# Decoder layer on one core: gates of the first 256 tokens computed head by head during the query projection, and 56 pairs of expert row tiles in place of 52

## The chip, the cores and the metric

The kernel runs on one core of a Trainium2 chip. The metric is the device time of one execution in microseconds (us), lower is better. Engines are named as in the profile: PE is TensorE, DVE is VectorE, ACT is ScalarE, POOL is GpSimd and SP is SyncE, which here only issues DMA transfers.

## The reference

One decoding step of one layer of a hybrid model: a norm and a combined projection, two branches (a recurrent one and a retention one), their merge, and then a product-key expert layer ("PEER"). The change touches only the expert layer:

```python
def block(xb):
    q = (xb @ peer_wq).reshape(PEER_BLOCK, PEER_HEADS, 2, PEER_QDIM // 2)
    s = jnp.einsum('bhpd,hpnd->bhpn', q, peer_keys).astype(F32)
    sv, si = lax.top_k(s, PEER_TOPK)
    cand = sv[:, :, 0, :, None] + sv[:, :, 1, None, :]
    sc, flat = lax.top_k(cand.reshape(PEER_BLOCK, PEER_HEADS, PEER_TOPK * PEER_TOPK), PEER_TOPK)
    i1 = jnp.take_along_axis(si[:, :, 0], flat // PEER_TOPK, axis=-1)
    i2 = jnp.take_along_axis(si[:, :, 1], flat % PEER_TOPK, axis=-1)
    e = i1 * N_KEYS + i2
    gate = jax.nn.softmax(sc, axis=-1)
    h = jax.nn.gelu(jnp.einsum('bhkd,bd->bhk', peer_u[e], xb).astype(F32), approximate=False)
    return jnp.einsum('bhk,bhkd->bd', (gate * h).astype(xb.dtype), peer_v[e])
```

There are 576 tokens of width 2048 (512 of the prompt, 64 of the samples), 8 heads, 2 sets of 128 keys for each head, 16 picked of each, and 128 x 128 = 16,384 experts.

## The kernel before, in words

Nothing is gathered. The kernel computes all 16,384 experts for all tokens: `gelu(peer_u x)` for 128 row tiles of 128 experts each, multiplies by a dense table of gates (`gate_rows`, in HBM, zero but for the picked experts), and multiplies by `peer_v` in the next stage (`finish_stage`). Every float32 product is made of three passes over float32r parts (a high part cast by ACT, a low part by subtraction on DVE, the helper `low` at line 140).

`gates_stage` (line 1909) has these phases; each engine has its own program, in the order written, and semaphores tie them together.

- **Norm and query projection**, eight turns (`route`, one head each). In a turn PE multiplies the tokens by two weight tiles (x = 0, 1), 192 matmuls of 288 columns in the order x = 0 then x = 1, then forms the scores against 128 keys with 10 small matmuls. ACT copies the product out, casts the high parts of the next turn's two weights (`wh`) and copies the scores. DVE makes the low parts of the next turn's weights (`wl`) and then picks the top 16 of 128 for each of the five token tiles, for x = 0 and x = 1. All raw query weights after the first two pass through one buffer `w`: SP starts a transfer only when DVE has made the low part of the weight before it.
- **Plain row tiles** (`tile`): 96 matmuls each. In `segments`, four tiles make one turn of a loop of five, and beside each tile DVE does a quarter of the gates of one token tile (`early`, k = 0 to 3): sums of the two picks (`cand`, 256 for each head), top 16 of 256, the two indices by comparison with an iota and a sum, softmax (exp by ACT), and the cell of the dense table. Four more plain tiles follow while the sums of the pair phase are built: `PLAIN` = 24.
- **Pairs** of row tiles by a seven-product scheme of 2 x 2 blocks (`order`): 7 x 24 = 168 matmuls for two tiles, `PAIRED` = 52. The right-hand sums `t1` to `t4` are built once; one of them, `alone`, by three POOL operations.
- **Scatters**: POOL adds the gates to `gate_rows` by indirect DMA, one per token tile, head and pick: 5 x 8 x 16 = 640 of them. The first waits for the gates of token tile 0.
- **End**: SP loads the first group's hidden values and, when every scatter has landed, its gates. DVE and POOL multiply them (`weigh_first`), all engines meet at the end of the block, and the next stage begins.

These lines are what ties PE's turn i + 1 and SP's transfer to DVE's turn i, and the gates' first load to the scatters:

```python
                        if c == 0:
                            pe.wait_ge(v_s.sem, v_s.of(i, f"w{x}", 1))
...
                        sp.wait_ge(v_s.sem, v_s.of(i, "w1", 1) if x == 0 else v_s.of(i, "w0"))
                    sp.dma_start(w[:, :, :], a["w_q"][2 * i + 2 + x]).then_inc(wt, 16)
...
                if x == 3:
                    for n in range(NTT):
                        sp.wait_ge(scattered[n], 16 * SLOTS)
```

## Time and profile before

| | |
|---|---|
| three runs | 5709.43, 5717.18 (median), 5722.97 us |
| the profiled execution | 5710.7 us, span of its trace 5708.9 us, mean granted PE clock 0.992 |
| busy in the span | PE 5588.4 us (98%), DVE 3725.3 us (65%), ACT 2193.3 us (38%), POOL 1346.3 us (24%) |
| the stage changed | about 2507 to 4243 us of the span |

How to read it: a percentage of busy time says which engine has the least room over the whole program, not what a change in one phase costs. The views used below are the waits of one engine in a stretch, the timeline of one engine (each row: start in us from the span's start, duration in us, engine, line, instruction, and in square brackets how long the engine sat idle before it and on what), the table of stretches and the views of single lines.

### The profile page before, as it was taken

The page shows a single profiled execution, that of the slowest core. Times are in us where ns is not written, and L with a number is a line of the kernel's source. Part 1 is how long each engine was busy: PE and PEld are TensorE (multiplying, and loading weights), DVE is VectorE, ACT ScalarE, POOL GpSimd, SP SyncE. Part 2 cuts the span into 40 slices and gives each one's busy share as a digit, 9 for nine tenths or more (in the row PEclk, how much of TensorE's full clock was granted, in tenths as well). Part 3 has the DMA queues.
Part 4 walks back from the last instruction along what each step waited for, and adds up shares of the span by engine and source line. Part 5 has one row for each costly group of instructions (what it writes and reads, how often), then busy time and mean ns, then how long its engine had stood idle before and what let it go on. Part 6 is the DMA issues. An engine that isn't in the chain of part 4 may idle for free. (4 is left out here: it accounts for less than half of the span.)

```text
span 5708.9 us, 109194 instructions
## 1 busy us (share of the span) xinstructions
PE 5588.4 (98%) x47164; PEld 5436.5 (95%) x47164; DVE 3725.3 (65%) x4942; ACT 2193.3 (38%) x2763; POOL 1346.3 (24%) x872
## 2 busy tenths in 40 slices
PE   8999999999999999989999999999979999999999
PEld 7888889999999999989999999999979999999998
DVE  5565652323237633246888777777768999889898
ACT  3333332222223332122223333333435555655555
POOL 1000000000002200000377888888850000000000
PEclk9999999999999999999999999999989999999999
DMA  3111112323226753322245555555564343443432
GB/s 105 39 53 39 52 49 100 112 90 106 88 100 230 250 197 112 134 96 73 81 104 128 122 122 125 115 122 125 119 179 158 129 176 128 150 161 130 172 131 80
DMA packets 289086, 682.62 MB, mean 120 GB/s; under 512 B 108288, under 2 KB 123520, under 8 KB 265728
## 3 DMA queue, kind: packets, MB, share of 16 engines
q1 hardware_dynamic: 187376, 618.99, 32.0%
q0 software_dynamic: 94208, 38.09, 5.5%
q10 hardware_dynamic: 7056, 19.00, 0.9%
...
## 5 line engine op out<-in xcount | busy, mean ns | idle before, releaser
L2318 POOL DMA_INDIRECT gate_rows<-ah_shares,ah_cells x640 | 1186.5, 1854 | 253.8 <-issue 198.5
L2709 PE MATMUL ps<-va_h_high,va_v_high 128*128 128x288 f32 x3584 | 1056.5, 295 | 30.6 <-DVE va_h_low L140 26.7
L2711 PE MATMUL ps<-va_h_high,va_v_low 128*128 128x288 f32 x3584 | 1057.8, 295 | 0.0
L2710 PE MATMUL ps<-va_h_low,va_v_high 128*128 128x288 f32 x3584 | 1056.8, 295 | 0.0
L2709 PEld LDWEIGHTS ps<-va_h_high,va_v_high 128*128 128x128 f32 x3584 | 673.6, 188 | 31.4 <-DVE va_v_low L140 26.9
L2711 PEld LDWEIGHTS ps<-va_h_high,va_v_low 128*128 128x128 f32 x3584 | 673.6, 188 | 0.0
L2710 PEld LDWEIGHTS ps<-va_h_low,va_v_high 128*128 128x128 f32 x3584 | 673.6, 188 | 0.0
L140 DVE TENSOR_TENSOR ah_ul<-ah_u,ah_uh 128x1024 fp32r<-128x1024 f32 (+1 forms) x336 | 442.1, 1316 | 322.0 <-ACT ah_uh L2255 281.9
L2255 ACT CAST ah_uh<-ah_u 128x1024 fp32r<-128x1024 f32 x312 | 327.4, 1050 | 491.8 <-PE ps L2195 485.2
L140 DVE TENSOR_TENSOR rwkv_wl<-ret_w,rwkv_wh 128x2048 fp32r<-128x2048 f32 (+1 forms) x137 | 258.5, 1887 | 379.0 <-ACT rwkv_wh L1270 312.6
L2194 PE MATMUL ps<-hn_low,ah_uh 128*128 128x288 f32 x1664 | 492.4, 296 | 0.0
L2195 PE MATMUL ps<-hn_high,ah_ul 128*128 128x288 f32 x1664 | 491.7, 295 | 0.0
L2193 PE MATMUL ps<-hn_high,ah_uh 128*128 128x288 f32 x1664 | 488.2, 293 | 0.1
L1165 PE MATMUL ps<-rwkv_hn_high,rwkv_wh 128*128 128x288 f32 x1632 | 480.6, 310 | 0.7 <-PEq L225 0.7
L1166 PE MATMUL ps<-hn_low,rwkv_wh 128*128 128x288 f32 x1632 | 456.7, 295 | 0.0
L2193 PE MATMUL ps<-ah_tsum,ah_uh 128*128 128x288 f32 x1248 | 368.6, 295 | 0.0
L2194 PE MATMUL ps<-ah_tsum,ah_uh 128*128 128x288 f32 x1248 | 368.5, 295 | 0.0
L2195 PE MATMUL ps<-ah_tsum,ah_ul 128*128 128x288 f32 x1248 | 366.9, 294 | 0.0
L1169 PE MATMUL ps<-rwkv_hn_high,rwkv_wl 128*128 128x288 f32 x1632 | 348.9, 294 | 0.0
L140 DVE TENSOR_TENSOR va_v_low<-va_v,va_v_high 128x1024 fp32r<-128x1024 f32 x256 | 301.9, 1221 | 38.2 <-ACT va_v_high L2750 35.4
L1165 PEld LDWEIGHTS ps<-rwkv_hn_high,rwkv_wh 128*128 128x128 f32 x1632 | 308.7, 189 | 13.6 <-issue 11.5
L642 PE MATMUL ps<-rwkv_hn_high,rwkv_wh 128*128 128x288 f32 (+1 forms) x992 | 302.5, 320 | 19.0 <-DVE hn_low L140 11.3
...
## 6 DMA issues: line engine op xcount, KB each, us to landing
...
va_v<-peer_v SPq DMA_DIRECT2D x96, 1024.0 KB, 7.3
ret_w<-w_ret SPq DMA_DIRECT2D x46, 1024.0 KB, 4.9
gate_rows<-mo_zeros POOLq DMA_DIRECT2D x128, 288.0 KB, 3.7
h_kept<-ah_h SPq DMA_DIRECT2D x128, 288.0 KB, 2.3
...
ah_v<-peer_v SPq DMA_DIRECT2D x30, 1024.0 KB, 5.0
```

The costliest lines, as they stand in the source:

```text
L140: return dve.tensor_tensor(out, whole, high.bitcast(F32), ALU.subtract)
L1165: pe.matmul(z[:, h, :], w, K.high[:, c, t], start=(c == 0), stop=False)
L1166: pe.matmul(z[:, h, :], w, K.low[:, c, t], start=False, stop=False)
L1169: last = pe.matmul(z[:, h, :], v, K.high[:, c, t], start=False, stop=(c == DC - 1))
L2193: pe.matmul(bank(j), ph[:, c, :], bh[:, c, :], start=(c == 0), stop=False)
L2194: pe.matmul(bank(j), ph[:, c, :], bl[:, c, :], start=False, stop=False)
L2195: last = pe.matmul(bank(j), pl[:, c, :], bh[:, c, :], start=False, stop=(c == KH - 1))
L2255: act.copy(ring(uh, j), source).then_inc(split, 1)
L2318: pool.indirect_dma_start(cell, bass.IndirectOffsetOnAxis(ap=cells[0:m, n, k:k + 1], axis=0), shares[0:m, n, k:k + 1], None, compute_op=AL ...
L2709: pe.matmul(z, ah[:, r, f], th[:, q, r, :], start=begin, stop=False, skip_group_check=True)
L2710: pe.matmul(z, ah[:, r, f], tl[:, q, r, :], start=False, stop=False, skip_group_check=True)
L2711: done = pe.matmul(z, al[r][:, f], th[:, q, r, :], start=False, stop=r == R - 1, skip_group_check=True)
```

## The change

The two token tiles 0 and 1 (256 tokens; `SOON = 2`) get their gates inside the query projection. At the end of its turn for head i, DVE does `combine(i)` for the two tiles, and in the next turn, behind the low parts of the weights, `share(i - 1)`; ACT's exponential for it stands behind its casts of the weights. The remaining three token tiles keep their place beside plain row tiles, so that loop has three turns in place of five, and `PLAIN` becomes 16 and `PAIRED` 56. POOL scatters heads 0 to 3 of the two tiles as soon as each head's gates are there, then builds `alone`, then scatters the rest. The diff without most of the new buffers:

```diff
@@ -1909,7 +1909,8 @@
 def gates_stage(nc, K, a, slots):
 
     top_v, top_i = K.top
-    EARLY = 4 * NTT
+    SOON = 2
+    EARLY = 4 * (NTT - SOON)
     PLAIN = EARLY + 4
     PAIRED = (ROWS - PLAIN) // 2
     SLOTS = PH * TOPK
@@ -1956,6 +1957,22 @@
+        r_cand, base = over("r_cand", [P, SOON, TOPK * TOPK], slots_at)
+        r_eq, base = over("r_eq", [P, SOON, TOPK * TOPK], base)
+        r_cells, base = over("r_cells", [P, SOON, SLOTS], base, U32)
...
@@ -2022,11 +2039,12 @@
 
         def segments(eng, tile, early, late=1):
 
-            if late:
+            if late == 1:
                 tile(0, 0, True)
-            with eng.Fori(0, NTT) as i:
+            late = min(late, 1)
+            with eng.Fori(SOON, NTT) as i:
                 for k in range(4):
-                    tile(4 * i + k + late, (k + late) % 2, True)
+                    tile(4 * i + k + late - 4 * SOON, (k + late) % 2, True)
                     early(i, k)
@@ -2037,6 +2055,9 @@
             sp.dma_start(w[:, :, :], a["w_q"][0]).then_inc(wt, 16)
             sp.dma_start(keys[:, :, :], a["keys"]).then_inc(keyed, 16)
             sp.dma_start(w1[:, :, :], a["w_q"][1]).then_inc(w1_in, 16)
+            sp.dma_start(r_few[:, :], a["c_iota"][:, 0:TOPK]).then_inc(consts, 16)
+            for n in range(SOON):
+                sp.dma_start(r_token[:, n:n + 1], a["c_iota"][0:1, :].rearrange("o p -> p o")).then_inc(consts, 16)
@@ -2215,6 +2236,12 @@
+            def soon_exp(turns):
+                act.wait_ge(diff, turns)
+                act.activation(r_gate[:, :, :], r_gate[:, :, :], ACT.Exp).then_inc(exped, 1)
+
+                if i is not first_turn:
+                    soon_exp(i)
                 for x in range(2):
                     act.wait_ge(pe_s.sem, pe_s.of(i, f"s{x}"))
                     act.wait_ge(v_s.sem, v_s.of(i, str(x), 1))
                     act.copy(sc[:, x, 0:4, :], K.ps[:, 4 + 2 * x, :].rearrange("p (n k) -> p n k", n=4))
                     act.copy(sc[0:TS, x, 4, :], K.ps[0:TS, 5 + 2 * x, 0:NK]).then_inc(a_s.step(f"s{x}"), 1)
-            every_turn(act, PH, route)
+            route(first_turn, False)
+            with act.Fori(1, PH - 1) as i:
+                route(i, False)
+            route(PH - 1, True)
 
             def early(i, k):
                 if k == 2:
-                    act.wait_ge(diff, i + 1)
+                    act.wait_ge(diff, PH + i - SOON + 1)
                     act.activation(ids[:, 2, :, :], ids[:, 2, :, :], ACT.Exp).then_inc(exped, 1)
-            segments(act, tile, early)
+            tile(0, 0, True)
+            soon_exp(PH)
+            segments(act, tile, early, 2)
@@ -2262,6 +2296,8 @@
             tile(PLAIN - 3, 1, True)
             chain_high(2, t2)
             act.wait_ge(lone, 1)
+            for n in range(SOON):
+                act.wait_ge(scattered[n], 16 * TOPK * PH // 2)
             act.copy(t3[0], alone[:, :, :]).then_inc(t_high, 1)
             tile(PLAIN - 2, 0, False)
@@ -2303,30 +2339,34 @@
         @block.gpsimd
         def _(pool):
             pool.memset(sc[:, :, NTT - 1, :], 0.0).then_inc(zeroed, 1)
-            pool.wait_ge(v_s.sem, v_s.of(PH - 1, "1"))
-            pool.tensor_tensor(alone[:, :, :], b22[0].bitcast(F32), b12[0].bitcast(F32), ALU.subtract)
-            pool.drain()
-            pool.tensor_tensor(alone[:, :, :], alone[:, :, :], b22[1].bitcast(F32), ALU.add)
-            pool.drain()
-            pool.tensor_tensor(alone[:, :, :], alone[:, :, :], b12[1].bitcast(F32), ALU.subtract).then_inc(lone, 1)
-
-            def scatter(n, h):
+            def lone_sum():
+                pool.wait_ge(v_s.sem, v_s.of(PH - 1, "1"))
+                pool.tensor_tensor(alone[:, :, :], b22[0].bitcast(F32), b12[0].bitcast(F32), ALU.subtract)
+                pool.drain()
+                pool.tensor_tensor(alone[:, :, :], alone[:, :, :], b22[1].bitcast(F32), ALU.add)
+                pool.drain()
+                pool.tensor_tensor(alone[:, :, :], alone[:, :, :], b12[1].bitcast(F32), ALU.subtract).then_inc(lone, 1)
+
+            def scatter(n, h, source):
                 m = P if n < NTT - 1 else TS
                 if h:
                     pool.wait_ge(scattered[n], 16 * TOPK * h)
                 for k in range(TOPK * h, TOPK * h + TOPK):
-                    pool.indirect_dma_start(cell, bass.IndirectOffsetOnAxis(ap=cells[0:m, n, k:k + 1], axis=0),
+                    pool.indirect_dma_start(cell, bass.IndirectOffsetOnAxis(ap=source[0:m, n, k:k + 1], axis=0),
                                             shares[0:m, n, k:k + 1], None, compute_op=ALU.add)\
                         .then_inc(scattered[n], 16)
 
-            pool.wait_ge(ided, 1)
             for h in range(PH):
-                scatter(0, h)
-            for n in (1, 3):
-                pool.wait_ge(ided, n + 2)
+                pool.wait_ge(ided, h + 1 if h < PH // 2 else PH + 1)
+                if h == PH // 2:
+                    lone_sum()
+                for n in range(SOON):
+                    scatter(n, h, r_cells if h < PH // 2 else cells)
+            for tiles in ((2, 3), (4,)):
+                pool.wait_ge(ided, PH + tiles[-1])
                 for h in range(PH):
-                    scatter(n, h)
-                    scatter(n + 1, h)
+                    for n in tiles:
+                        scatter(n, h, cells)
             weigh_first(pool, 0)
         @block.vector
@@ -2353,6 +2393,67 @@
+            first_turn = 0
+            dve.wait_ge(consts, 16 + 16 * SOON)
+            dve.tensor_scalar(r_token[:, 1:2], r_token[:, 1:2], float(P), None, ALU.add)
+
+            def combine(i):
+
+                grid = [P, SOON, TOPK, TOPK]
+                dve.tensor_tensor(r_cand[:, :, :].rearrange("p n (x y) -> p n x y", x=TOPK),
+                                  r_val[:, 0, :, :].unsqueeze(3).broadcast_to(grid),
+                                  r_val[:, 1, :, :].unsqueeze(2).broadcast_to(grid), ALU.add)
+                dve.drain()
+                for n in range(SOON):
+                    dve.max(r_best[:, n, 0:8], r_cand[:, n, :])
+                dve.drain()
+                for n in range(SOON):
+                    dve.max_index(r_flat[:, n, 0:8], r_best[:, n, 0:8], r_cand[:, n, :])
+                    dve.match_replace(r_eq[:, n, :], r_best[:, n, 0:8], r_cand[:, n, :], LEAST)
+                dve.drain()
+                for n in range(SOON):
+                    dve.max(r_best[:, n, 8:16], r_eq[:, n, :])
+                dve.drain()
+                for n in range(SOON):
+                    dve.max_index(r_flat[:, n, 8:16], r_best[:, n, 8:16], r_eq[:, n, :])
+                dve.tensor_tensor(r_gate[:, :, :], r_best[:, :, :], r_best[:, :, 0:1].broadcast_to([P, SOON, TOPK]),
+                                  ALU.subtract).then_inc(diff, 1)
+                dve.drain()
+                dve.tensor_scalar(r_pos[:, 0, :, :], r_flat[:, :, :], 4, None, ALU.logical_shift_right)
+                dve.tensor_scalar(r_pos[:, 1, :, :], r_flat[:, :, :], 15, None, ALU.bitwise_and)
+                dve.drain()
+                dve.tensor_copy(r_posf[:, :, :, :], r_pos[:, :, :, :])
+                dve.drain()
+                e = r_eq[:, :, :].rearrange("p n (x y) -> p n x y", x=TOPK)
+                for x in range(2):
+                    dve.tensor_tensor(e, r_posf[:, x, :, :].unsqueeze(3).broadcast_to(grid),
+                                      r_few[:, :].unsqueeze(1).unsqueeze(1).broadcast_to(grid), ALU.is_equal)
+                    dve.drain()
+                    dve.tensor_tensor(e, e, r_idx[:, x, :, :].unsqueeze(2).broadcast_to(grid), ALU.mult)
+                    dve.drain()
+                    dve.tensor_reduce(r_ids[:, x, :, :], e, AX.X, ALU.add)
+                    dve.drain()
+                dve.scalar_tensor_tensor(out=r_ids[:, 0, :, :], in0=r_ids[:, 0, :, :], scalar=float(NK),
+                                         in1=r_ids[:, 1, :, :], op0=ALU.mult, op1=ALU.add)
+                dve.drain()
+                dve.scalar_tensor_tensor(out=r_cell[:, :, :], in0=r_ids[:, 0, :, :], scalar=float(T),
+                                         in1=r_token[:, 0:SOON].unsqueeze(2).broadcast_to([P, SOON, TOPK]),
+                                         op0=ALU.mult, op1=ALU.add)
+                dve.drain()
+                dve.tensor_copy(r_cells[:, :, :].rearrange("p n (h k) -> p n h k", h=PH)[:, :, i, :], r_cell[:, :, :])
+                dve.drain()
+
+            def share(i):
+
+                dve.wait_ge(exped, i + 1)
+                dve.tensor_reduce(r_total[:, 0:SOON], r_gate[:, :, :], AX.X, ALU.add)
+                dve.drain()
+                dve.reciprocal(r_total[:, 0:SOON], r_total[:, 0:SOON])
+                dve.drain()
+                dve.tensor_tensor(shares[:, 0:SOON, :].rearrange("p n (h k) -> p n h k", h=PH)[:, :, i, :], r_gate[:, :, :],
+                                  r_total[:, 0:SOON].unsqueeze(2).broadcast_to([P, SOON, TOPK]), ALU.mult).then_inc(ided, 1)
+                dve.drain()
+
             def route(i, last):
                 for x in range(2):
                     if last:
@@ -2362,6 +2463,8 @@
                     else:
                         dve.wait_ge(a_s.sem, a_s.of(i, f"w{x}"))
                         low(dve, wl[:, x, :, :], w[:, :, :], wh[:, x, :, :]).then_inc(v_s.step(f"w{x}"), 1)
+                if i is not first_turn:
+                    share(i - 1)
                 for x in range(2):
                     dve.drain()
                     dve.wait_ge(a_s.sem, a_s.of(i, f"s{x}"))
@@ -2380,10 +2483,20 @@
                         dve.max_index(idx[:, n, 8:16], val[:, n, 8:16], s2[:, n, :])
                     dve.drain()
                     dve.tensor_copy(top_v[:, :, 2 * i + x, :], val[:, :, :])
+                    dve.tensor_copy(r_val[:, x, :, :], val[:, 0:SOON, :])
+                    dve.tensor_copy(r_idx[:, x, :, :], idx[:, 0:SOON, :])
                     dve.tensor_copy(top_i[:, :, 2 * i + x, :], idx[:, :, :]).then_inc(v_s.step(str(x)), 1)
                     dve.drain()
-            every_turn(dve, PH, route)
-            dve.wait_ge(consts, 32)
+                combine(i)
+            route(first_turn, False)
+            with dve.Fori(1, PH - 1) as i:
+                route(i, False)
+            route(PH - 1, True)
+            share(PH - 1)
+            dve.tensor_copy(cells[:, 0:SOON, SLOTS // 2:SLOTS], r_cells[:, :, SLOTS // 2:SLOTS]).then_inc(ided, 1)
+            dve.wait_ge(consts, 16 + 16 * SOON + 32)
+            dve.tensor_scalar(token[:, :], token[:, :], float(P * SOON), None, ALU.add)
+            dve.drain()
```

What this does on DVE: the following rows are a piece of VectorE's order after the change, the end of a turn of the query projection (`ah_r_` names are the new buffers for two token tiles). Before, the loop's branch stood right behind the copy to `top_i`.

```order
L2483 MAX_INDEX ah_idx<-ah_val,ah_s_27843 128x8 x5
L2485 ISA
L2485 COPY top_v<-ah_val 128x5x16
L2486 COPY ah_r_val<-ah_val 128x32
L2487 CAST ah_r_idx<-ah_idx 128x32
L2488 REGISTER_ALU
L2488 COPY top_i<-ah_idx 128x5x16
L2403 TENSOR_TENSOR ah_r_cand<-ah_r_val 128x512
L2408 MAX ah_r_best<-ah_r_cand 128x8 x2
L2411 MAX_INDEX ah_r_flat<-ah_r_best,ah_r_cand 128x8
L2412 MATCH_REPLACE ah_r_eq<-ah_r_best,ah_r_cand 128x256
```

Eighteen more rows of the new buffers follow before the branch, so a turn ends later on DVE by the whole of `combine`. At the head of the turn after it, the order on DVE is now this, from the two low parts to the first pick:

```order
L140 TENSOR_TENSOR ah_ul<-ah_u,ah_uh 128x2048 x2
L2449 TENSOR_REDUCE ah_r_total<-ah_r_gate 128x2
L2451 RECIPROCAL ah_r_total<-ah_r_total 128x2
L2453 TENSOR_TENSOR ah_shares<-ah_r_gate,ah_r_total 128x2x16
L2473 MAX ah_val<-ah_sc 128x8 x5
```

These are the rows of the last turn, where the low parts are those of the first two expert tiles; the three rows of `share` stand between them and the picks. On GpSimd the whole stage stood like this before:

```order
L2303 UNCONDITIONAL_BRANCH
L2305 MEMSET ah_sc 128x2x128
L2307 TENSOR_TENSOR ah_alone<-hn_high 128x2304
L2309 TENSOR_TENSOR ah_alone<-ah_alone,hn_low 128x2304
L2311 TENSOR_TENSOR ah_alone<-ah_alone,hn_low 128x2304
L2318 DMA gate_rows<-ah_shares,ah_cells 9437184x1 x640
L2300 TENSOR_TENSOR ah_hidden<-ah_hidden,ah_gate 128x4x288 x2
```

and after the change like this:

```order
L2339 UNCONDITIONAL_BRANCH
L2341 MEMSET ah_sc 128x2x128
L2355 DMA gate_rows<-ah_shares,ah_r_cells 9437184x1 x128
L2344 TENSOR_TENSOR ah_alone<-hn_high 128x2304
L2346 TENSOR_TENSOR ah_alone<-ah_alone,hn_low 128x2304
L2348 TENSOR_TENSOR ah_alone<-ah_alone,hn_low 128x2304
L2355 DMA gate_rows<-ah_shares,ah_cells 9437184x1 x512
L2336 TENSOR_TENSOR ah_hidden<-ah_hidden,ah_gate 128x4x288 x2
```

The three sums of `alone` moved behind the first 128 scatters.

## Rows read from the trace of the kernel before

**Rows 1.** TensorE's waits, 2480 to 2780 us (total, times, longest)

```profile
PE ps L2150 <- DVE hn_low L140: 10.5, 2, 8.9
```

**Rows 2.** TensorE's waits, 2780 to 4300 us

```profile
PE ps L2709 <- DVE va_h_low L140: 26.7, 1, 26.7
...
PE ps L2127 <- DVE ah_ul L140: 5.2, 1, 5.2
```

**Rows 3.** Timeline of VectorE in the query projection (start, duration, instruction, [idle before])

```profile
2574.80 2.29 DVE L140 TENSOR_TENSOR ah_wl<-ah_w,ah_wh 128x2048 fp32r<-128x2048 f32 x1 [0.60 <-issue]
...
2610.96 2.29 DVE L140 TENSOR_TENSOR ah_wl<-ah_w,ah_wh 128x2048 fp32r<-128x2048 f32 x1 [6.90 <-ACT ah_wh L2228]
...
2628.44 2.29 DVE L140 TENSOR_TENSOR ah_wl<-ah_w,ah_wh 128x2048 fp32r<-128x2048 f32 x1 [0.55 <-issue]
...
2637.63 2.29 DVE L140 TENSOR_TENSOR ah_wl<-ah_w,ah_wh 128x2048 fp32r<-128x2048 f32 x1 [6.89 <-ACT ah_wh L2228]
```

**Rows 4.** Timeline of ScalarE in the query projection

```profile
2605.61 0.64 ACT L2221 COPY ah_qt<-ps 128x576 f32<-128x576 f32 x1 [10.36 <-PE ps L2154]
...
2634.11 0.64 ACT L2221 COPY ah_qt<-ps 128x576 f32<-128x576 f32 x1 [10.36 <-PE ps L2154]
```

**Rows 5.** DMA issues, 2560 to 2760 us (count, KB each, landing)

```profile
ah_w<-w_q SPq DMA_DIRECT2D x12, 1024.0 KB, 4.8
```

**Rows 6.** DMA issues, 2830 to 3020 us

```profile
ah_u<-peer_u SPq DMA_DIRECT2D x15, 1024.0 KB, 6.2
```

**Rows 7.** Timeline of VectorE in the gates of one token tile

```profile
2826.49 2.29 DVE L2397 TENSOR_TENSOR ah_cand<-top_v 128x2048 f32 x1
...
2828.85 2.71 DVE L2402 MAX8 ah_best<-ah_cand 128x8 f32<-128x256 f32 x8
...
2831.64 0.09 DVE L2405 MATCH_VALUE_LOAD ah_flat<-ah_best,ah_cand 128x8 f32 x1
...
2838.18 2.29 DVE L140 TENSOR_TENSOR ah_ul<-ah_u,ah_uh 128x2048 fp32r<-128x2048 f32 x1
...
2843.17 0.09 DVE L2413 MATCH_VALUE_LOAD ah_flat<-ah_best,ah_cand 128x8 f32 x1
...
2846.35 0.27 DVE L2414 TENSOR_TENSOR ah_ids<-ah_best 128x128 f32<-128x128 f32 x1
...
2846.71 0.29 DVE L2417 TENSOR_SCALAR ah_pos<-ah_flat 128x128 uint32<-128x128 uint32 x1
...
2850.16 2.29 DVE L2425 TENSOR_TENSOR ah_eq<-ah_posf,ah_few 128x2048 f32<-128x2048 f32 x1
...
2876.41 2.29 DVE L2397 TENSOR_TENSOR ah_cand<-top_v 128x2048 f32 x1
```

**Rows 8.** Timeline of VectorE from 2760 us

```profile
2767.53 7.15 DVE L140 TENSOR_TENSOR ah_ul<-ah_u,ah_uh 128x2048 fp32r<-128x2048 f32 x1 [0.28 <-issue]
...
2774.61 7.28 DVE L2397 TENSOR_TENSOR ah_cand<-top_v 128x2048 f32 x1
```

**Rows 9.** Timeline of GpSimd from 2760 us

```profile
2767.33 5.20 POOL L2307 TENSOR_TENSOR ah_alone<-hn_high 128x2304 f32<-128x2304 f32 x1 [259.16 <-DVE top_i L2383]
```

**Rows 10.** Timeline of ScalarE, gelu of the second row tile

```profile
2776.07 0.65 ACT L2243 ACTIVATE ah_h<-ps 128x576 f32<-128x576 f32 x1 [10.12 <-PE ps L2131]
```

**Rows 11.** Stretches: PE, PEld, DVE, ACT, POOL busy, PE clock, DMA

```profile
2790.00:2795.00 5.00, 1.35 (x5) 1.35 (x6) 4.84 (x11) 0.98 (x1) 0.00 (x0) 0.84 0.33 85
```

**Rows 12.** Line 2318, the scatters (durations; first and last start)

```profile
L2318 POOL DMA_INDIRECT gate_rows<-ah_shares,ah_cells x640: 1413/1748/3461, 2821.8 to 4225.8; - x160
```

**Rows 13.** Line 2283, once in each pair

```profile
L2283 ACT COPY ah_p<-ps x52: 379/382/398, 3062.0 to 4201.7; 128x288 f32<-128x288 f32 x52
```

**Rows 14.** Timeline of VectorE, end of the expert stage

```profile
4220.62 0.46 DVE L2490 TENSOR_TENSOR ah_h<-ah_h,ps 128x288 f32<-128x288 f32 x1 [2.72 <-PE ps L2195]
...
4238.19 4.46 DVE L2300 TENSOR_TENSOR ah_hidden<-ah_hidden,ah_gate 128x1152 f32<-128x1152 f32 x2 [17.11 <-DMA ah_gate<-gate_rows]
```

**Rows 15.** Timeline of SyncE there

```profile
4228.66 0.92 SPq L2110 DMA_DIRECT2D ah_gate<-gate_rows  x2
```

16 lines of the change are left out of this document (15 added, 1 removed).

## The prediction

> **What bounds the kernel now.** I read the waits of PE first. In the query projection PE waits only in its first turn, where the norm is still running [rows 1]; from there to the end of the pairs it has one wait of 5.2 us [rows 2], and then one of 26.7 us at the end of the stage [rows 2]. So PE paces the whole stage, and everything else is cover. The question is how thin the cover is where the change puts work, and for that I read DVE's timeline in the projection.
>
> A turn there is 28.5 us for PE: ACT's copies behind the second product stand at 2605.61 and 2634.11 [rows 4]. DVE's own turn, from one low part of a second weight to the next, is 26.67 us (2610.96 to 2637.63) [rows 3]. It holds two low parts of 2.3 us, the picks (the low part at 2610.96 and the picks behind it end at 2628.44, 17.5 us), and 6.9 us in which DVE stands still between the low parts: the second weight can be sent for only when the first low part is done, takes 4.8 us to land [rows 5], and is then cast by ACT. DVE works in order, so nothing placed behind the picks can slip into that gap. The room is 28.5 - 26.7 = 1.8 us a turn, plus what DVE is ahead. That is little: the low part that PE needs for turn 2 starts at 2574.80 and ends at 2577.1 [rows 3], and PE wants it about 2580 (turn 2's second product ends at 2605.6, and a turn's two products are some 25.6 of its 28.5 us).
>
> **The added work on DVE, for each head.** 24 instructions of `combine`, 4 copies, 3 of `share`. The same operations stand in the gates of one token tile [rows 7], there for eight heads (2048 elements and eight calls), here for two tiles (512 and two calls). An element costs (2.29 - 0.27)/(2048 - 128) = 1.05 ns, from the two sizes of TENSOR_TENSOR there.
> - `cand`: 2.36 us from start to next start at 2048 elements, less 1536 x 1.05 ns: 0.75.
> - Six more passes over 512 elements (two comparisons, two products, two reductions): at 0.75 to 0.8 each, 4.7.
> - MAX8: eight take 2.79 us, so two take 0.7, with the drain 0.8; twice, 1.6.
> - Index and replace: eight pairs take 6.54 us; two, 1.7. Index alone: eight take 3.18; two, 0.8.
> - The difference, two integer operations, a cast, two fused ones and a strided copy: a drained one of 128 elements takes 0.36 from start to start, so 0.26 to 0.3 at 32: together 1.7.
> - Four copies of 32 elements without drains, 0.1 each: 0.4.
> - `share`, three drained small ones: 0.9.
>
> The sum is 12.6 us a head; I take C = 12.7. It can't be under 6.4 (7 passes of 512 and 10 of 256 elements, 6144 x 1.05 ns, no fixed part at all), and from these rows it can hardly be above 14.5, that is 0.06 us more on each of 31.
>
> The Trainium skill ("VectorE: DVE Perf Modes", the section on the TRN2 errata) gives a float32 TENSOR_TENSOR of N elements (N + 151)/0.96 ns; the trace's 2.29 us at 2048 agrees. With such single durations in place of distances from start to start, an estimate of mine from that page, C would be about 11.5 and the result some 10 us lower. The page also says that small tiles each pay the fixed part, which speaks against work in pieces of two tiles.
>
> **The turn becomes 39.4 us.** 26.67 + 12.7, against PE's 28.5, so PE now waits about 11 us in each turn. Step by step: turn 0 has `combine` without `share`, so the low part for turn 2 starts at 2574.8 + 11.8 = 2586.6. Six turns later, 6 x 39.4 = 236.4, DVE starts the low part of the first expert tile, 2823.0. The second follows after 2.3, the picks and the second low part take 17.5, `share(6)` and `combine(7)` 12.7, the last `share` with a copy and the token base 1.4: the low part of the third expert tile starts at 2856.9 and ends at 2859.2. PE starts its third tile then. Before, it started it when the second was done, 2776.0 [rows 10]. Delay: 83 us. In one formula, the delay is 8 x C less 18.6.
>
> PE restarts slowly after such waits: after its 5.2 us wait the granted clock was 0.84 of full in the next stretch [rows 11]. In the projection this lies under DVE's 11 us and costs nothing; behind the third tile's wait it costs about 1.
>
> **What else moves.**
> - Weights under way together with scatters: 6.2 us to land [rows 6] in place of 4.8 [rows 5]. The scatters begin with head 0's gates, about 2600, so five of the gaps can grow by 0 to 1.4 us: +4.
> - `alone`: its three POOL operations held DVE up before. A low part that takes 2.29 us lasted from 2767.53 to 2774.68, until 2.15 us after POOL's own operation had ended at 2772.53 [rows 8, 9], and the next likewise. PE's 5.2 us wait came from that. After the change the three come behind 128 scatters of 2.20 us (1404 us over 639 [rows 12]), near 2880, again beside two-input work of DVE, which has no lead there. I take the same loss, net 0, bounds -5 and +8.
> - Beside plain tiles a turn of four takes 49.9 us [rows 7], 12.5 a tile. A pair takes (4201.7 - 3062.0)/51 = 22.35 us [rows 13]. Four pairs in place of eight tiles: 4 x (25.0 - 22.35) = -10.5 us.
> - The end. Before, the last join of DVE starts at 4220.62 [rows 14], the last scatter at 4225.8 [rows 12], the gates' load at 4228.66 [rows 15], and DVE multiplies until 4242.7 [rows 14]. After the change the scatters begin near 2600 in place of 2822, and with the three POOL operations between them they end near 4030; the pairs end after 4290. So the load goes out as soon as the third product of the last pair is done, about 13 us before the joins are. It then shares the queues with the loads of values and hidden rows, and I expect DVE's product to end 6 to 7 us behind the last join: 4227.5 in place of 4242.7, so -15 us (bounds -9 and -19). The remaining wait of PE is some 11 us of the 26.7.
> - ACT's small exponentials stand behind its casts and under DVE's low part of 2.3 us; two more table switches lie beside PE's tiles. The three small loads at the start are issued behind the weights and are wanted 20 us later. The eight fewer steps of gates beside plain tiles give nothing, since PE had no wait there but the one. All of these I cost at 0; if the exponential came late, `share` would wait, up to 1 us a turn.
>
> **Sum.** 83 + 1 + 4 + 0 - 10.5 - 15 = +62.5 us. Against the profiled execution, 5710.7, that is 5773; against the median of the runs shown, 5717.2, 6.5 us more, it is 5780. I give 5778.
>
> **Rivals.**
> - *It is faster.* The two gains, 25.5 us, stand whatever DVE does. They win if the added work is cheap enough: the sum is 8 x C - 39, zero at C = 4.9 us. Then the turn would be 31.5 us, PE would wait 3 a turn, and below C = 1.8 nothing at all, with 5692 us at best. Against it: elements alone cost 6.4 us. I give it 3 in 100.
> - *The gap absorbs part of it.* If the transfer of the second weight were not bound to DVE's first low part, or work slipped into the 6.9 us, the turn would be 32.5 us: 8 x C less 7 x 6.9 = 48, total 5730. Against it: `share` and `combine` both stand behind both low parts, and SP's wait names the low part. With cheaper operations (C of 9 to 10) it would be 5750 to 5757. Together 8 in 100.
> - *Dearer.* `alone` lands where DVE is the bound and costs its full three operations of 5.2 us, every gap takes 6.2 us and more to land, and the end gains only 9: 5778 + 8 + 5 + 6 = 5797. In the range. Beyond it, if each transfer under the scatters took 3 us more than now, 5803 and more: 4 in 100.
> - *The gates are not early*, because the scatters are held by something else: then the end still waits and 15 us are missing, 5793. Against it: POOL needs 70 us for a head's 32 scatters and gets a head each 39. 3 in 100.
> - *No change within 0.2%* (11 us, about what a measurement of this kernel can tell from none) needs C near 5 to 6: 2 in 100.
>
> **Numbers.** The forecast has 80 in 100 with bounds 8 x (C - 1.6) to 8 x (C + 1.6), that is 13 us to each side, and with them the bounds of landing, `alone` and end: 5753 to 5803. Faster 0.03, same 0.02, slower 0.95.
>
> **What the profile after should show.** DVE's low parts of second weights 39 us apart, each turn with a 7 us gap still in it; PE's waits in the projection on those low parts, six or seven of them of 9 to 11 us; the third expert tile 80 us later; scatters from 2600; PE's wait at the end 10 to 12 us in place of 26.7. The prediction falls if a turn stays under 30 us, which means that the instructions on 32 and 512 elements cost half of what their distance suggests, or if PE's wait at the end does not shrink.

## The result, and the profile after

The changed kernel takes 5773.4 us (median of 6 runs, 5762.4 to 5778.7), the kernel before 5714.6 in the runs taken beside it: a ratio of 1.0106, 95% interval [1.0096, 1.0116]. It is slower by some 59 us. The forecast was 5778, 4.6 us above. The profiled execution has a span of 5766.3 us and a time of 5768.1, at a mean granted clock of 0.987 where before's was 0.992.

First the page: the busy time of each engine.

```profile
span 5766.3 us, 109322 instructions
## 1 busy us (share of the span) xinstructions
PE 5592.4 (97%) x47068; PEld 5439.0 (94%) x47068; DVE 3787.4 (66%) x5143; ACT 2210.4 (38%) x2793; POOL 1339.2 (23%) x872
```

These shares give nothing away: PE still shows 97% (98% before) and DVE 66% (65% before). The loss is local, so the waits of PE are read next, by stretch (total, times, longest). The first two rows are from 2480 to 2870 us, the other two, after the mark, from 2870 to 4360.

```profile
PE ps L2171 <- DVE ah_wl L140: 54.4, 6, 10.0
PE ps L2148 <- DVE ah_ul L140: 15.4, 2, 9.7
...
PE ps L2822 <- DVE va_h_low L140: 16.5, 1, 16.5
...
PE ps L2148 <- DVE ah_ul L140: 1.4, 1, 1.4
```

Before, PE waited for no low part of a weight in the projection, only for the norm in its first turn (10.5 us [rows 1], still there); now each of its last six turns begins with a wait of 8.1 to 10.0 us for one. The second row is the waits for the first and the third expert tile, 9.7 and 5.7 us. The later two rows answer to the 26.7 and the 5.2 us of [rows 2]. Where the 9 us come from stands in DVE's timeline (start, duration, instruction, [idle before, releaser]). The rows are the low parts of the first weights of three turns, with that of a second weight at 2631.33, then those of the first and of the third expert tile:

```profile
2582.46 2.29 DVE L140 TENSOR_TENSOR ah_wl<-ah_w,ah_wh 128x2048 fp32r<-128x2048 f32 x1 [0.27 <-issue]
...
2621.97 2.29 DVE L140 TENSOR_TENSOR ah_wl<-ah_w,ah_wh 128x2048 fp32r<-128x2048 f32 x1 [0.59 <-issue]
2631.33 2.29 DVE L140 TENSOR_TENSOR ah_wl<-ah_w,ah_wh 128x2048 fp32r<-128x2048 f32 x1 [7.07 <-ACT ah_wh L2255]
...
2661.79 2.29 DVE L140 TENSOR_TENSOR ah_wl<-ah_w,ah_wh 128x2048 fp32r<-128x2048 f32 x1 [0.55 <-issue]
...
2820.96 2.29 DVE L140 TENSOR_TENSOR ah_ul<-ah_u,ah_uh 128x2048 fp32r<-128x2048 f32 x1 [0.23 <-issue]
...
2853.86 2.29 DVE L140 TENSOR_TENSOR ah_ul<-ah_u,ah_uh 128x2048 fp32r<-128x2048 f32 x1 [0.25 <-issue]
```

A turn of DVE is 39.8 us ((2820.96 - 2582.46)/6; 26.7 before [rows 3]), and inside it DVE still stands still for 7.07 us, ahead of the row at 2631.33.

At the other end, DVE's timeline where the pairs stop, and the line once in each pair:

```profile
4288.00 0.45 DVE L2603 TENSOR_TENSOR ah_h<-ah_h,ps 128x288 f32<-128x288 f32 x1 [2.73 <-PE ps L2216]
4293.06 4.78 DVE L2336 TENSOR_TENSOR ah_hidden<-ah_hidden,ah_gate 128x1152 f32<-128x1152 f32 x2 [4.61 <-DMA ah_gate<-gate_rows]
```

```profile
L2319 ACT COPY ah_p<-ps x56: 380/382/393, 3039.9 to 4269.1; 128x288 f32<-128x288 f32 x56
```

The product with the gates is over at 4297.8, 9.8 us after the start of the last join; before it was 22.0 us [rows 14]. A pair takes 22.35 us as before [rows 13]. The scatters, by their line:

```profile
L2355 POOL DMA_INDIRECT gate_rows<-ah_shares,ah_cells x512: 1417/1754/3304, 2878.0 to 4021.5; - x171
L2355 POOL DMA_INDIRECT gate_rows<-ah_shares,ah_r_cells x128: 1541/1542/3553, 2595.0 to 2855.6; - x128
```

They now stop at 4021.5, some 270 us before the stage does; before, the last one began 5 us behind the last join [rows 12, 14].

For the experiments one more measure is used, the **stage length**: from GpSimd's memset of `ah_sc` at the stage's start to PE's first matmul that waits for `va_h_low`. It was 1739.5 us before and is 1799.6 after, so 60.2 us arise inside the stage. It is known for one execution of each kernel, the profiled one. The stage starts between 2501 and 2522 us in these executions, for reasons ahead of it; so single spans differ by more than the stages do. A table behind the experiments has the stage length of each.

### The profile page after: what moved, and what is told of

It reads as the page before. It is cut to its first block and busy times, and to the rows that moved or that the text cites. A ratio compares the mean times of both kernels' runs of the same rounds, so it can differ in the third digit from the quotient of the medians.

```text
span 5766.3 us, 109322 instructions
## 1 busy us (share of the span) xinstructions
PE 5592.4 (97%) x47068; PEld 5439.0 (94%) x47068; DVE 3787.4 (66%) x5143; ACT 2210.4 (38%) x2793; POOL 1339.2 (23%) x872
## 3 DMA queue, kind: packets, MB, share of 16 engines
q1 hardware_dynamic: 188960, 619.00, 31.9%
## 5 line engine op out<-in xcount | busy, mean ns | idle before, releaser
L2822 PE MATMUL ps<-va_h_high,va_v_high 128*128 128x288 f32 x3584 | 1056.8, 295 | 20.1 <-DVE va_h_low L140 16.5
L2355 POOL DMA_INDIRECT gate_rows<-ah_shares,ah_cells x512 | 958.2, 1871 | 187.4 <-issue 161.9
L2289 ACT CAST ah_uh<-ah_u 128x1024 fp32r<-128x1024 f32 x336 | 352.5, 1050 | 530.5 <-PE ps L2216 523.7
L2215 PE MATMUL ps<-hn_low,ah_uh 128*128 128x288 f32 x1792 | 530.3, 296 | 0.0
L2216 PE MATMUL ps<-hn_high,ah_ul 128*128 128x288 f32 x1792 | 529.5, 295 | 0.0
L2214 PE MATMUL ps<-hn_high,ah_uh 128*128 128x288 f32 x1792 | 525.7, 293 | 0.1
L2214 PE MATMUL ps<-ah_tsum,ah_uh 128*128 128x288 f32 x1344 | 396.9, 295 | 0.0
L2215 PE MATMUL ps<-ah_tsum,ah_uh 128*128 128x288 f32 x1344 | 396.8, 295 | 0.0
L2216 PE MATMUL ps<-ah_tsum,ah_ul 128*128 128x288 f32 x1344 | 395.1, 294 | 0.0
L2216 PEld LDWEIGHTS ps<-hn_high,ah_ul 128*128 128x128 f32 x1792 | 336.8, 188 | 0.0
L2214 PEld LDWEIGHTS ps<-hn_high,ah_uh 128*128 128x128 f32 x1792 | 336.1, 188 | 0.3 <-DVE ah_ul L140 0.3
L2215 PEld LDWEIGHTS ps<-hn_low,ah_uh 128*128 128x128 f32 x1792 | 336.1, 188 | 0.0
```

What stands on the lines that cost most here:

```text
L2214: pe.matmul(bank(j), ph[:, c, :], bh[:, c, :], start=(c == 0), stop=False)
L2215: pe.matmul(bank(j), ph[:, c, :], bl[:, c, :], start=False, stop=False)
L2216: last = pe.matmul(bank(j), pl[:, c, :], bh[:, c, :], start=False, stop=(c == KH - 1))
L2289: act.copy(ring(uh, j), source).then_inc(split, 1)
L2355: pool.indirect_dma_start(cell, bass.IndirectOffsetOnAxis(ap=source[0:m, n, k:k + 1], axis=0), shares[0:m, n, k:k + 1], None, compute_op=A ...
L2822: pe.matmul(z, ah[:, r, f], th[:, q, r, :], start=begin, stop=False, skip_group_check=True)
```

## The experiments

Every time is a median, with the lowest and highest run; every ratio is against runs of the kernel before taken beside them (their medians lie between 5708.6 and 5715.1 us), with its 95% interval. Two theories stood at the start. **A**: DVE's added work, in order behind both low parts, sets the turn. **B**: the early scatters cost the time, by slowing weights or GpSimd. Diffs are against the changed kernel unless said otherwise.

**1. Little work in each turn.** `combine` is cut to three small operations; its gates and cells are not those of the reference.

```
-   dve.tensor_tensor(r_cand[:, :, :].rearrange("p n (x y) -> p n x y", x=TOPK),
...
-   dve.tensor_tensor(r_gate[:, :, :], r_best[:, :, :], r_best[:, :, 0:1].broadcast_to([P, SOON, TOPK]),
+   dve.tensor_tensor(r_gate[:, :, :], r_val[:, 0, :, :], r_val[:, 0, :, 0:1].broadcast_to([P, SOON, TOPK]),
                      ALU.subtract).then_inc(diff, 1)
    dve.drain()
-   dve.tensor_scalar(r_pos[:, 0, :, :], r_flat[:, :, :], 4, None, ALU.logical_shift_right)
...
-   dve.scalar_tensor_tensor(out=r_cell[:, :, :], in0=r_ids[:, 0, :, :], scalar=float(T),
+   dve.scalar_tensor_tensor(out=r_cell[:, :, :], in0=r_few[:, :].unsqueeze(1).broadcast_to([P, SOON, TOPK]),
+                            scalar=float(T), in1=r_token[:, 0:SOON].unsqueeze(2).broadcast_to([P, SOON, TOPK]),
```

> The changed kernel with combine cut to its subtraction, one constant cell and the strided copy: the sums, both top-16 searches and the one-hot passes of the first 256 tokens are left out, so their gates and cells are not the reference's, and everything else (scatters from head 0, 16 plain tiles, 56 pairs, one wait at the end) stays. Theory A (VectorE's in-order chain is the whole cost): the added work falls from 12.9 to about 2.2 us a head, the turn on VectorE is 29 us, PE has nearly no wait in the projection, and what is left are the two gains, pairs -10.4 and end -12: 5692 to 5697 us, faster than the kernel before. Theory B (the early scatters, their traffic and GpSimd beside VectorE, or the slow restart of PE's clock lengthen the turns): turns stay over 35 us and the time over 5740.

Measured: 5756.0 us (5748.4 to 5770.8), 1.0074 [1.0054, 1.0095]. A miss of 60 us, and A seemed in trouble. The DMA issues of 2600 to 2820 us (count, KB each, us to landing) and DVE's timeline say what happened:

```profile
ah_w<-w_q SPq DMA_DIRECT2D x9, 1024.0 KB, 13.0
```

```profile
2662.21 2.29 DVE L140 TENSOR_TENSOR ah_wl<-ah_w,ah_wh 128x2048 fp32r<-128x2048 f32 x1 [18.60 <-ACT ah_wh L2255]
```

The work was gone, but a weight now took 13.0 us to land in place of 4.9. My own edit had made that, as experiment 2 shows: the cells came from `r_few` and the token alone, so every head's 32 scatters added to the same 16 rows of 256 neighbouring cells. The kernel tests two things at once and settles nothing on A.

**2. The same with cells spread over the experts**, from the first pick of each half (gates and cells are again not the reference's). Against kernel 1:

```
-   dve.scalar_tensor_tensor(out=r_cell[:, :, :], in0=r_few[:, :].unsqueeze(1).broadcast_to([P, SOON, TOPK]),
...
+   dve.scalar_tensor_tensor(out=r_ids[:, 0, :, :], in0=r_idx[:, 0, :, :], scalar=float(NK),
+                            in1=r_idx[:, 1, :, :], op0=ALU.mult, op1=ALU.add)
+   dve.drain()
+   dve.scalar_tensor_tensor(out=r_cell[:, :, :], in0=r_ids[:, 0, :, :], scalar=float(T),
```

> As the first light run, but each token's cells are made of its own picks (the two index lists combined element by element), so that the early scatters fall all over the table and not into 16 rows; the sums, the searches among 256 and the one-hot passes are still left out, so gates and cells of the first 256 tokens are not the reference's. In the light run the weights took 13.0 us to land in place of 4.9. If those narrow cells were the reason, the weights land in 5 us again, VectorE's turn is 29.4 us, PE waits under 2 us a turn and the two gains show: 5690 to 5700 us. If the scatters as such hold the weights up as soon as VectorE no longer does, the landing stays over 8 us and the time over 5730.

Measured: 5690.5 us (5687.9 to 5694.8), 0.9962 [0.9948, 0.9977]: as expected. It is 19 us below the kernel before and so 78 below the changed one (59 above). The DMA issues of the same stretch, and PE's waits:

```profile
ah_w<-w_q SPq DMA_DIRECT2D x9, 1024.0 KB, 4.8
```

```profile
PE ps L2791 <- DVE va_h_low L140: 15.7, 1, 15.7
...
PE ps L2148 <- DVE ah_ul L140: 3.6, 2, 2.9
...
PE ps L2171 <- DVE ah_wl L140: 0.9, 2, 0.5
```

All 128 early scatters are there, GpSimd works as before, and PE waits for weights in the projection for 0.9 us in all. So the scatters don't cost the time; the work does. The 19 us are also the gain that the change would hold if its work were nearly free.

**3. All the work, no early scatter.** GpSimd waits for the last head, then forms `alone`, then scatters (with it, not shown, ScalarE's wait for the early scatters goes and all cells are copied at once).

```
-   pool.wait_ge(ided, h + 1 if h < PH // 2 else PH + 1)
-   if h == PH // 2:
+   if h == 0:
+       pool.wait_ge(ided, PH + 1)
        lone_sum()
    for n in range(SOON):
-       scatter(n, h, r_cells if h < PH // 2 else cells)
+       scatter(n, h, cells)
```

> The changed kernel, but GpSimd first waits for all gates of the two tiles, then forms alone, then scatters; VectorE's and PE's programs stay. Theory A: turns stay 39.5 us (gaps 9.2 in place of 9.4), the scatters run from about 2875 to 4280, 5 us behind the point where the gates' load could go out, so 5773 + 4 at the end, up to 5 more by alone in another place: 5772 to 5783 us. Theory B: without early scatters the turns fall under 35 us and the time to about 5740.

Measured: 5780.2 us (5774.3 to 5788.1), 1.0126 [1.0103, 1.0148]. The turns are 39.2 us (lows at 2620.02, 2659.24, 2698.57, 2737.64, 2776.81):

```profile
PE ps L2171 <- DVE ah_wl L140: 51.5, 6, 9.1
...
PE ps L2820 <- DVE va_h_low L140: 19.4, 1, 19.4
```

With runs 2 and 3 both halves are apart: work without scatters keeps the loss, scatters without work don't have it. B falls. The 0.55 us between the turns of 39.2 and 39.75 are all that the scatters add to one. Begun this much later the scatters end near 4288, in time with the joins, and PE waits 19.4 us at the end in place of 16.5. The stage is 9.7 us longer than the changed kernel's: beside those 3 us, `alone` now begins 0.2 us ahead of the third expert tile's low part, which takes 6.97 us in place of 2.29.

**4. Half the work a turn.** One token tile in the projection, four beside plain tiles (20 plain tiles, 54 pairs).

```
-   SOON = 2
+   SOON = 1
...
-   for tiles in ((2, 3), (4,)):
+   for tiles in ((1, 2), (3, 4)):
```

> SOON = 1: gates of 128 tokens in the projection in place of 256, 20 plain tiles, 54 pairs. Same number of added instructions less six, half the elements. Theory A: C falls from 12.9 to about 9.0 us (3.9 us of streamed elements and second calls), the turn from 39.7 to 35.9, the third tile's delay by 8 x 3.9 = 31 us; two pairs less give 5.2 back: 5773 - 31 + 5 = 5747 us. Theory B: half the scatters by then only if GpSimd were the limit, which it isn't, so the turn stays near 39 and the time is 5775 to 5779.

Measured: 5743.2 us (5737.4 to 5747.6), 1.0054 [1.0033, 1.0075]. The turn is 35.5 us (2691.79 to 2727.24), 4.3 less than with two tiles, and PE's waits are

```profile
PE ps L2171 <- DVE ah_wl L140: 29.3, 6, 5.5
```

Half the tokens save only a third of the 12.9 us: a pass of one tile takes 0.42 us where one of two takes 0.69. The wait at the end is 14.3 us, where it was 16.5 with two tiles.

**5. The same work in the gap.** `combine` of the turn before is put between the two low parts, where DVE stands still.

```
    low(dve, wl[:, x, :, :], w[:, :, :], wh[:, x, :, :])
+   if x == 0 and i is not first_turn:
+       combine(i - 1)
```

> The changed kernel with combine(i - 1) moved on VectorE from the end of turn i - 1 to between the two low parts of turn i, where VectorE stood still 7 us in each turn. Same instructions. Theory A: the turn is 39.7 - 7.1 = 32.7 us, the first expert tile's low part comes 54 us earlier, the last combine still stands before the third tile's low part, which comes 41 us earlier: 5773 - 41 = 5732 us. If the 7 us did not depend on VectorE's order (the transfer of the second weight would shift too), nothing changes: 5773.

Measured: 5727.0 us (5718.0 to 5739.9), 1.0028 [1.0016, 1.0039]. No operation is less; 43 of the 59 us are gone, and the turn is 32.3 us, where 39.75 less the gap of 7.1 is 32.7. PE's waits:

```profile
PE ps L2148 <- DVE ah_ul L140: 22.9, 3, 17.7
PE ps L2824 <- DVE va_h_low L140: 16.7, 1, 16.7
...
PE ps L2171 <- DVE ah_wl L140: 10.4, 8, 2.9
```

The 17.7 us are the wait for the third expert tile. The last picks and the last `combine` stand ahead of its low part, as they did in the changed kernel; there PE came to it later and waited 5.7 us.

**6. A shorter gap instead.** The second weight gets its own raw buffer, `w1`, so its transfer doesn't wait for the first low part (the cast and the low part, not shown, read it there).

```
-   sp.wait_ge(v_s.sem, v_s.of(i, "w1", 1) if x == 0 else v_s.of(i, "w0"))
-   sp.dma_start(w[:, :, :], a["w_q"][2 * i + 2 + x])
+   sp.wait_ge(v_s.sem, v_s.of(i, f"w{x}", 1))
+   sp.dma_start((w, w1)[x][:, :, :], a["w_q"][2 * i + 2 + x])
```

> The changed kernel with a second buffer for the raw query weights (the one of the first turn, used on), so that the second weight's transfer no longer waits for VectorE's first low part; combine stays at the end of the turn. Theory A: the 7 us gap between the low parts closes, the turn is 32.7 us, and the third tile comes some 43 us earlier: 5730 us, as with combine inside the gap. If ACT's casts, not the transfer, hold the second low part, the gap stays at 4 us or more and the time is above 5745.

Measured: 5724.4 us (5720.8 to 5735.3), 1.0030 [1.0017, 1.0043], like experiment 5. The two low parts now stand one behind the other, and the turn is 32.7 us, shown by the first of them in two turns:

```profile
2608.49 4.49 DVE L140 TENSOR_TENSOR ah_wl<-ah_w,ah_wh 128x2048 fp32r<-128x2048 f32 x2 [0.59 <-ACT ah_wh L2257]
...
2641.17 4.49 DVE L140 TENSOR_TENSOR ah_wl<-ah_w,ah_wh 128x2048 fp32r<-128x2048 f32 x2 [0.55 <-ACT ah_wh L2257]
```

Two quite different ways out of the gap give 43 and 44 us, near the 7 x 6.9 = 48 by which the second rival was worked out.

**7. The price of the end.** The kernel *before*, without the last token tile's 128 scatters (their gates are missing) and SyncE's wait for them, so that the gates are ready when the joins are.

```
-   scatter(n + 1, h)
+   if n == 1:
+       scatter(n + 1, h)
```

> The kernel before, with the 128 scatters of the last token tile left out and no wait for them, so the last 64 tokens get no expert output: the scatters end some 280 us before the pairs do, and nothing else changes. It prices the end by itself. If the gain at the end is that of the changed kernel (VectorE's product of hidden values and gates ends 9.8 us behind the last join in place of 22.0), the time falls by 10 to 13 us, to 5702 to 5705. If only the prediction's 15 to 17 us, 5698. If the end was not held by the scatters, 5714.

Measured: 5700.7 us (5689.5 to 5704.8), 0.9976 [0.9968, 0.9985]: 9 us less by the medians, 14 by the ratio (8.6 to 18 by its interval). The wait that was 26.7 [rows 2] is

```profile
PE ps L2710 <- DVE va_h_low L140: 12.8, 1, 12.8
```

The stage is 14.1 us shorter. That is the gain to be had at the end, with no early gates at all. DVE's product ends 9.6 us behind the last join, 12.4 us earlier than before. The rest lies between that end and ScalarE's first cast of the next stage, which begins 1.9 us behind it in the kernel before, 3.8 us in the changed one and 0.4 us here:

```profile
4244.54 1.04 ACT L2803 CAST va_v_high<-ah_v 128x1024 fp32r<-128x1024 f32 x1 [22.75 <-PEq L1919]
```

```profile
4301.66 1.04 ACT L2916 CAST va_v_high<-ah_v 128x1024 fp32r<-128x1024 f32 x1 [12.49 <-PEq L1920]
```

```profile
4231.20 1.04 ACT L2804 CAST va_v_high<-ah_v 128x1024 fp32r<-128x1024 f32 x1 [8.86 <-PEq L1919]
```

No run shows why these three differ.

**8. One tile, in the gap, and the third expert tile's low part ahead of the last `combine`.** To the edits of 4 and 5 comes

```
+   tile(0, 0, True)
+   dve.drain()
    combine(PH - 1)
    share(PH - 1)
...
-   segments(dve, tile, early, 0)
```

> Gates of 128 tokens in the projection (C = 9.0 us), combine(i - 1) between the two low parts of turn i, and the low part of the third expert tile ahead of the last combine. Theory A: VectorE's turn is 26.9 - 7.1 + 9.0 = 28.8 us against PE's 28.5, so PE hardly waits; two pairs gain 5.2 and the end 12: 5697 to 5703 us, faster than the kernel before. If the added work costs by its amount and not by its place in VectorE's order, it stays near the 5743 of the run with one tile.

Measured: 5704.6 us (5697.7 to 5714.9), 0.9990 [0.9981, 0.9998]. The projection has no wait at all, but

```profile
PE ps L2148 <- DVE ah_ul L140: 16.2, 1, 16.2
```

stands behind it, for the fourth expert tile. DVE's and GpSimd's timelines there:

```profile
2783.49 7.28 DVE L2507 TENSOR_TENSOR ah_cand<-top_v 128x2048 f32<-128x2048 f32 x1
2790.84 2.71 DVE L2512 MAX8 ah_best<-ah_cand 128x8 f32<-128x256 f32 x8
```

```profile
2783.44 5.18 POOL L2344 TENSOR_TENSOR ah_alone<-hn_high 128x2304 f32<-128x2304 f32 x1 [61.60 <-DVE ah_cells L2567]
2791.54 5.04 POOL L2346 TENSOR_TENSOR ah_alone<-ah_alone,hn_low 128x2304 f32<-128x2304 f32 x1 [2.93 <-issue]
```

DVE's two-input operation begins 0.05 us behind GpSimd's and takes 7.28 us in place of 2.29; the MAX8 behind it reads one tensor and takes its usual 2.71 beside the next of GpSimd's. (The Trainium skill, "SBUF — State Buffer", the section on the two separate sides, says that a vector operation with two inputs in SBUF and a GpSimd operation that reads SBUF exclude each other: the one that starts first holds the shared ports for its whole instruction. The trace agrees, with 7.28 us in place of 2.29.)

**9. Each low part one step earlier beside plain tiles.** Against 8:

```
-   t = 4 * (i - SOON) + k
-   if t:
-       tile(t, k % 2, True)
+   t = 4 * (i - SOON) + k + 1
+   tile(t, t % 2, True)
    early(i, k)
```

> The run with one tile in the gap, with one more step of order: in the first quarter turns beside plain tiles each low part stands one step earlier on VectorE, so that the fourth expert tile's low part no longer waits for the last combine and for a quarter of the gates of another token tile. That run had one wait of 16.2 us there. Theory (VectorE's order alone makes PE's waits): most of it goes, but GpSimd's three operations for alone still begin then and hold two of VectorE's operations up by 5 us each, which leaves 3 to 8 us of waiting: 5691 to 5697 us. If the wait came from the amount of work, it only moves on to the next tile and the time stays at 5704.

Measured: 5705.1 us (5699.3 to 5715.6), 0.9997 [0.9988, 1.0006]. A miss: the early waits fell to 3.1 us, and a new one came at the other end of the plain tiles:

```profile
3009.36 0.61 PE L2148 MATMUL ps<-hn_high,ah_uh 128*128 128x288 f32 x1 [10.21 <-DVE ah_ul L140]
```

```profile
2989.25 2.56 DVE L2578 TENSOR_TENSOR ah_chain<-hn_high 128x2304 f32<-128x2304 f32 x1
...
3007.02 2.29 DVE L140 TENSOR_TENSOR ah_ul<-ah_u,ah_uh 128x2048 fp32r<-128x2048 f32 x1
```

The low part of a last plain tile stood behind 17.8 us of sums for the pairs.

**10. `alone` two heads later**, away from the first expert tiles. Against 9:

```
-   if h == PH // 2:
+   if h == PH - 2:
        lone_sum()
```

> The same with alone formed two heads' scatters later (some 70 us), when VectorE has regained a lead. If the collision of GpSimd's operations with VectorE's two-input operations is what is left of PE's wait among the first tiles, 3 to 8 us more go: 5686 to 5692 us. If not, as the run beside it.

Measured: 5700.3 us (5697.5 to 5714.8), 0.9989 [0.9980, 0.9998]. The step itself gave 4.8 us by the medians, whose ranges overlap, and 4.5 by the stage. PE's waits among the first tiles are hardly shorter, 1.8 and 1.0 us in place of 3.1; but over the 8 us behind the 3.1 its clock was 0.63, which is 3.0 us lost, and behind the two short ones it was 1.00. The level was missed because the 10.2 us wait of experiment 9 was still there, which I had not yet seen when I wrote it down.

**11 and 12. The low part ahead of the sums** (on ScalarE too, its cast ahead of the first sum's), added to 10 with one token tile (11), and the same with two (12):

```
+   tile(PLAIN - 3, 1, True)
    dve.wait_ge(t_high, 1)
...
-   tile(PLAIN - 3, 1, True)
```

> One tile in the gap, early low parts, late alone, and the last wait found in the traces taken away: where the plain tiles end, the low part of the last plain tile but one stood behind both chains of sums, which made PE wait 10.2 us; here ACT casts it ahead of its first sum and VectorE lowers it between the two chains. PE should then have under 4 us of waits between the start of the projection's second turn and the end of the pairs. Theory A: 5700 to 5705 less 10 and less the 3 us that alone cost: 5688 to 5694 us, faster than the kernel before. If waits only move on, it stays at 5700.

Measured (11): 5701.5 us (5696.2 to 5707.4), 0.9978 [0.9967, 0.9988]. A miss: 5688 to 5694 were expected, and it stayed at experiment 10's 5700.3. The wait moved once more, to the first pair: `ps L2214 <- DVE ah_ul`, 9.6 us, behind the sums that had been put off. The ratio is lower than that of experiment 10 because the runs of the kernel before beside it have a median of 5715.1 us, where those beside 10 had 5708.6. By the stage, 11 is 7.4 us below the kernel before and 10 is 8.8, so this step gained nothing.

> The same order with 256 tokens (SOON = 2), 16 plain tiles and 56 pairs: all that the change does, in another place on VectorE. Theory A: its turn is 32.4 us against PE's 28.5; with a lead of some 10 us to lose it costs about 6 x 3.9 - 5 = 18 us of waits, against two more pairs than the run beside it (5.2 us): 5700 to 5708 us, slower than with 128 tokens, and 65 us faster than the change as it was made. If the amount of work decided and not its place, it would be nearer to 5773 than to 5714.

Measured (12): 5765.1 us (5759.6 to 5768.2), 1.0085 [1.0071, 1.0099], a miss of 60 us. PE's waits, and the chain behind the longest, in the timelines of ScalarE and GpSimd:

```profile
PE ps L2214 <- DVE ah_ul L140: 39.4, 1, 39.4
...
PE ps L2171 <- DVE ah_wl L140: 12.9, 8, 2.9
```

```profile
3018.84 2.11 ACT L2301 CAST ah_tsum<-ah_alone 128x2304 fp32r<-128x2304 f32 x1 [35.34 <-POOL ah_alone L2348]
```

```profile
2997.61 5.61 POOL L2344 TENSOR_TENSOR ah_alone<-hn_high 128x2304 f32<-128x2304 f32 x1
```

At head 6 `alone` stands behind 192 scatters when each head has 32, and not behind 96 as in 11, where it was formed from 2854.56 on. So it came 140 us later, ScalarE waited 35.3 us for it, and the first pair behind both. A line that moved well for one size was wrong for the other. Without that wait the kernel would be near 5726; that is worked out, not run.

The stage lengths of the profiled executions, in us, against the 1739.5 of the kernel before. Each is from one execution; experiment 1's was the slowest of its four runs, 15 us above their median. For most kernels the difference agrees with that of the medians to about 1 us. For 11 and 12, which were run beside the same runs of the kernel before, it is 6 us off for both, and for 7 it is 5:

| kernel | stage | difference |
|---|---|---|
| changed | 1799.6 | +60.2 |
| 1, little work, few cells | 1799.4 | +59.9 |
| 2, little work, spread cells | 1720.1 | -19.3 |
| 3, no early scatter | 1809.3 | +69.9 |
| 4, one tile | 1772.4 | +32.9 |
| 5, in the gap | 1756.6 | +17.2 |
| 6, two buffers | 1754.8 | +15.4 |
| 7, before, fewer scatters | 1725.4 | -14.1 |
| 8, one tile in the gap | 1733.8 | -5.6 |
| 9, low parts earlier | 1735.1 | -4.3 |
| 10, late `alone` | 1730.6 | -8.8 |
| 11, low part ahead of the sums | 1732.0 | -7.4 |
| 12, the same with two tiles | 1783.6 | +44.2 |

## Why the prediction was right, point by point

- **The turn.** 39.4 us were forecast, 39.8 measured. In it C was 12.7, of which the trace shows 12.9: the turn less 26.67 and less 0.2 for the weight. By parts: from `cand` at 2609.79 to the end of the copy of cells that starts at 2621.20 it is 11.6 us, and `share` 1.1. The passes over 512 elements start 0.76 us apart (0.75 to 0.8 assumed). What let it be sized was to take distances between starts and not durations. (The rule from "VectorE: DVE Perf Modes" in the Trainium skill is right on a single one, 0.69 us at 512 elements in the trace, and by such durations the sum was 11.5: too low by 1.4 us a head, 11 us in the end.)
- **The third expert tile.** 83 us late by the formula. Its low part ends at 2856.15, in an execution whose stage starts 3.05 us earlier; so 2859.2 by the clock of the profile before, against 2776.0 there [rows 10]: 83.2. That it fits to 0.2 us is partly luck. The low part for turn 2 came 1.1 us earlier than forecast, the six turns took 2.1 us more than 6 x 39.4, and what follows them took 1.0 less. Experiments 2 and 3 show that the work alone makes this delay, 5 and 6 that its place behind both low parts counts as much as its amount.
- **Weights under the scatters: mis-sized.** +4 was the term. A weight took 4.9 us to land and the gap was 7.0 to 7.2 in place of 6.9: about +1, and that already lies in the 83.2. The 6.2 us that I had taken [rows 6] belong to a stretch with other loads under way.
- **The end: mis-sized.** -15 was the term, with 10 to 12 us left of PE's wait; the wait shrank by 10.3, to 16.5, which is above what the prediction said the profile should show. Two things make the difference. The load did go out ahead of the joins, at 4275.23, among those of the values and hidden rows, but GpSimd waited for it until 4290.18 and DVE until 4293.06, 15 to 18 us. So the product ended 9.8 us behind the start of the last join, and I had it at 6 to 7: 12.2 us earlier than before. Experiment 7 has the same 12.4. And the next stage's first cast followed that end by 3.8 us in place of 1.9, which takes 1.9 back and which I had not in the sum at all.
- **Pairs** (-10.5) as forecast, 22.35 us each. **Scatters** end at 4021.5 (4030 forecast). **`alone`** and the first tiles: 1.4 us of wait where 5.2 had been, inside the bounds.
- **The slow restart: mis-sized.** +1 was the term behind the third tile's wait. PE restarts there at 0.65 of the full clock over 8 us, a loss of 2.8 us. Before, the restart behind the 5.2 us wait was at 0.80 over 8 us, 1.6 us; the 0.84 of [rows 11] is of a stretch in which PE ran for only 1.35 us. The difference is 1.2.
- **The sum.** Up to the third tile's start the stage is 83.2 us longer, from there to the last join 12.8 shorter (4288.0 - 2856.2 against 4220.6 - 2776.0), from the last join to PE's first matmul behind it 10.3 shorter: 60.1, and the stage became 60.2 longer. The 12.8 are, to 0.3 us, the pairs' 10.5 and the 3.8 us less of wait among the first tiles, less the 1.2 of the restart. The forecast's +62.5 has 4 us of landing too many and 4 at `alone`, and 5 us too much gain at the end, errors that partly cancel: the mechanism was right, but that the sum is within 2.3 us is luck.
- **The rivals.** None came true, but the second named the right lever: with the gap used, by experiment 5 or 6, the loss shrinks from 59 us to 15 or 16. The first, faster, held only with the work cut out (experiment 2), at 5690 against the 5692 that it gave as the best case.

A count from PE's side comes to the same. Its waits are 87.7 us in place of 31.9, which is 55.8 more. Four pairs for eight tiles take off 10.5. And after each of the eight waits of 5.7 to 10 us PE restarts at half clock (1.2 GHz). The 8 us behind the restarts at 2584.81, 2624.32 and 2856.21, and behind the one of the kernel before at 2793.65 (PE, PEld, DVE, ACT, POOL busy, clock, DMA):

```profile
2584.81:2592.81 8.00, 8.00 (x47) 8.00 (x48) 1.14 (x1) 3.09 (x6) 0.00 (x0) 0.76 0.40 131
2624.32:2632.32 8.00, 8.00 (x42) 8.00 (x43) 0.99 (x1) 2.93 (x5) 6.78 (x5) 0.67 0.57 131
2856.21:2864.21 8.00, 8.00 (x41) 8.00 (x42) 7.85 (x25) 0.00 (x0) 7.17 (x2) 0.65 0.43 131
```

```profile
2793.65:2801.65 8.00, 8.00 (x50) 8.00 (x50) 7.61 (x29) 0.00 (x0) 0.00 (x0) 0.80 0.40 132
```

A clock of 0.76 over 8 us costs 1.9 us, 0.65 costs 2.8. The eight restarts have clocks from 0.65 to 0.82 and cost 17.1 us together, against 1.6 before. That makes 55.8 - 10.5 + 17.1 - 1.6 = 60.8, against 60.2. In the projection this cost is hidden, since DVE sets the turn and PE merely waits that much less.
